# Expert visits with one large and one small place, in a two-layer hybrid decoder trunk

**Trace summary.** One profiled execution on the slowest core, in us unless ns is written; L12 is line 12 of the kernel. 1 busy time (PEld: TensorE's weight loads), 2 busy tenths in 40 slices (PEclk: granted clock), 3 DMA queues, 4 the chain that ended last, 5 costly groups with the idle time before them and its releaser, 6 DMA issues. The chain is left out here.

```text
span 1737.8 us, 24963 instructions
## 1 busy us (share of the span) xinstructions
PE 1555.8 (90%) x10512; PEld 764.6 (44%) x10512; DVE 613.7 (35%) x1115; ACT 384.0 (22%) x706; POOL 197.8 (11%) x218
## 2 busy tenths in 40 slices
PE   6999999978999599999929999989999849999991
PEld 3444444556544233333314444459996423333330
DVE  4312100158002413112257279446566151221124
ACT  1012111133201011211143166142232011111112
POOL 0000000024000100100120024111131010010002
PEclk9999999989999699999959999998999959999996
DMA  5425241020021899999552211000011079999965
GB/s 181 145 97 194 107 172 49 0 97 1 16 82 49 325 376 428 425 426 426 208 184 88 97 48 49 25 2 2 27 50 62 24 280 373 428 428 425 417 270 193
DMA packets 59858, 316.02 MB, mean 182 GB/s; under 512 B 5137, under 2 KB 5265, under 8 KB 47121
## 3 DMA queue, kind: packets, MB, share of 16 engines
q1 hardware_dynamic: 40912, 262.68, 37.6%
q0 software_dynamic: 10992, 38.28, 5.9%
q10 hardware_dynamic: 7888, 14.13, 2.3%
HBM read 307.21 MB, written 33.03 MB: 196 GB/s over the span
## 5 line engine op out<-in xcount | busy, mean ns | idle before, releaser
L1106 PE MATMUL bank<-arena 128*32 128x512 f32 x3072 | 337.6, 599 | 1.7 <-DVE arena L1229 1.7
L437 PE MATMUL bank<-arena 128*128 128x512 f32 x512 | 222.1, 593 | 0.0
L1106 PEld LDWEIGHTS bank<-arena 128*32 128x32 f32 x3072 | 99.9, 111 | 235.8 <-issue 235.8
L1399 PE MATMUL bank<-arena 128*128 128x512 f32 (+1 forms) x448 | 193.0, 602 | 1.4 <-ACT arena L1502 1.4
L1135 PE MATMUL bank<-arena 128*32 128x512 f32 x1536 | 171.4, 594 | 0.0
L1291 DVE TENSOR_TENSOR arena<-arena,bank 64x512 f32<-64x512 f32 x48 | 33.2, 691 | 387.0 <-ACT arena L1160 387.0
L437 PEld LDWEIGHTS bank<-arena 128*128 128x128 f32 x512 | 96.3, 190 | 117.5 <-issue 117.5
L1311 POOL DMA_INDIRECT arena<-token_rows,index x60 | 56.9, 948 | 764.6 <-DVE index L1225 752.4
L1399 PEld LDWEIGHTS bank<-arena 128*128 128x128 f32 (+1 forms) x448 | 83.5, 192 | 103.3 <-issue 98.2
L904 PE MATMUL bank<-arena 128*128 128x512 f32 x256 | 110.5, 593 | 1.7 <-ACT arena L920 1.7
L1135 PEld LDWEIGHTS bank<-arena 128*32 128x32 f32 x1536 | 46.6, 110 | 97.1 <-issue 95.7
(11 more groups left out here) (343 smaller groups left out, 1798.9 us busy)
## 6 DMA issues: line engine op xcount, KB each, us to landing
arena<-in_moe_w SPq DMA_DIRECT2D x108, 2048.0 KB
arena<-in_w_in_e SPq DMA_DIRECT2D x11, 2048.0 KB, 8.9
slot_rows<-zero POOLq DMA_DIRECT2D x27, 512.0 KB, 5.7
slot_rows<-arena ACTq DMA_DIRECT2D x64, 192.0 KB, 13.3
arena<-in_w_out_e SPq DMA_DIRECT2D x4, 2048.0 KB, 8.7
token_rows<-arena SPq DMA_DIRECT2D x8, 512.0 KB, 2.6
arena<-in_rw_wr SPq DMA_DIRECT2D x2, 2048.0 KB, 12.6
arena<-in_rw_wk SPq DMA_DIRECT2D x2, 2048.0 KB, 7.9
```

The lines of the kernel that those rows point to most:

```text
L437: mm = nc.tensor.matmul(bank[:, 0:width], ut[:, kk, m * P:(m + 1) * P], w[:, kk, 0:width], start=kk == 0, stop=kk == KD - 1)
L1106: mm = nc.tensor.matmul(bank[H[s]][band * BAND:(band + 1) * BAND, :], b["xt"][:, s, kk, half, e * BAND:(e + 1) * BAND], b["w13"][:, k, ban ...
L1399: mm = nc.tensor.matmul(t.bank[i % BANKS][0:rows, :], left, right, start=n == 0, stop=n == len(pairs) - 1)
```

**Starting point.**

| | us |
|---|---|
| median of 3 runs (lowest, highest) | 1742.61 (1740.88, 1743.69) |
| profiled execution, own time | 1739.66 |
| its span | 1737.8 |
| TensorE busy in the span | 1555.8 |
| VectorE, ScalarE, GpSimd busy | 613.7, 384.0, 197.8 |
| mean DMA rate in the span | 182 GB/s |

**Computes.**

```python
for e in range(MOE_EXPERTS):                        # 16
    he = jax.nn.silu(t @ w1[e]) * (t @ w3[e])       # 1024 -> 512
    out = out + combine[:, e:e + 1] * (he @ w2[e])  # 512 -> 1024
```

```
layer 0: 53 61 52 52 86 80 79 65 68 85 65 68 46 49 57 58
layer 1: 64 49 62 57 69 57 53 65 96 73 57 66 62 68 62 64
```

**Patch.** A visit now has one **large** place of 96 slots (steps 0, 1 and 2) and one **small** place of 64 (steps 0 and 1), which may belong to any two experts. An expert with up to 64 tokens is listed for a small place; one with 65 to 96 for a large one; one with more for large places and, for a rest of up to 64, a small one. The first 64 tokens of expert 0 always take the small place of visit 0. Small lists that are left over take free large places. The number of visits is the larger of the number of large lists and half of all lists, rounded up.

In the third step only 32 slots are left, and the four bands share its columns: 256 instead of 512 columns for each product, in both the first and second products. Weights are laid out by expert (not by pair), so a visit's twelve loads have 1 MB each. For visit 0 only the small place's weights are loaded at once; those of the large place follow when the table's first entries are known. x is gathered in three pieces: 128 and 64 half rows for the large place, 128 for the small. There are eight stores a visit, four of them 1 KB rows. VectorE works out the table in two parts, entries 0 and 1 first (`listed(0, 2)`, `begins(0, 2)`), the rest after visit 0's x.

The core of the diff (semaphores, constants and scratch tensors left out):

```diff
-SLOTS = STEPS * P // 4
-MAX_VISITS = 18
+SMALL, LARGE = 2 * P // 4, 3 * P // 4
+STORES = 8
+MAX_VISITS = 16
...
 @block.sync
             for j in range(4):
-                if j == 3:
-                    sp.wait_ge(s_x, STEPS * 16)
-                sp.dma_start(b["w13"][:, 2 * j:2 * j + 2], w13[0, j]).then_inc(s_w13[j], 16)
+                sp.dma_start(b["w13"][:, 1, 2 * j:2 * j + 2], w13[0, j]).then_inc(s_w13[j], 16)
...
             n = visits(sp)
+            first = expert(sp, 0, 0)
+            for j in range(4):
+                sp.dma_start(b["w13"][:, 0, 2 * j:2 * j + 2], w13[bass.ds(first, 1), j]...).then_inc(s_w13[j], 16)
...
+            sp.wait_ge(s_meta, 3)
             with sp.Fori(0, n) as i:
-                later = (pair + EXPERTS * i) != 0
+                both = [expert(sp, e, i + 1) for e in range(2)]
+                later = (n - i - 1) != 0
                 for j in range(4):
-                    sp.wait_ge(s_w13[j], 16)
                     if j < 3:
                         sp.wait_ge(s_used, 3 * i + j + 1)
                     else:
                         sp.wait_ge(s_h, STEPS * i + STEPS)
-                    sp.dma_start(b["w13"][:, 2 * j:2 * j + 2], w13[bass.ds(pair, 1), j]..., cond=later)
+                    for e in range(2):
+                        sp.dma_start(b["w13"][:, e, 2 * j:2 * j + 2], w13[bass.ds(both[e], 1), j]..., cond=later)
...
 @block.tensor
+                    for k in (2 * j, 2 * j + 1):
+                        half, kk = divmod(k, KD // 2)
+                        for band in range(4):
+                            mm = nc.tensor.matmul(bank[H[2]][band * BAND:(band + 1) * BAND, 0:FF // 2], b["xta"][:, kk, half, SMALL:LARGE],
+                                                  b["w13"][:, 0, k, band * FF // 2:(band + 1) * FF // 2], start=k == 0, stop=k == KD - 1)
...
+                    for k in range(2):
+                        for band in range(4):
+                            mm = nc.tensor.matmul(bank[Y[2]][band * BAND:(band + 1) * BAND, 0:QUARTER], b["ht2"][:, k, j, :],
+                                                  b["w2"][:, 0, 2 * j + k, band * QUARTER:(band + 1) * QUARTER], ...)
...
 @block.scalar
+                act.wait_ge(s_ye, STEPS + STEPS * i + STEPS)
+                for band in range(4):
+                    act.dma_start(large_rows[bass.ds(tail, BAND), band * QUARTER:(band + 1) * QUARTER],
+                                  b["y2"][band * BAND:(band + 1) * BAND, :]).then_inc(s_st, 16)
...
 @block.vector
+            listed(0, 2)
+            nc.vector.tensor_copy(meta_of[:, :, 0:2], of_visit[0:1, :, 0:2]).then_inc(s_meta, 1)
+            nc.vector.tensor_copy(t.meta[:, 0:1], n_all[0:1, :]).then_inc(s_meta, 1)
+            dve.wait_ge(s_turned_b, 1)
+            index_b()
...
+            begins(0, 2)
+            dve.wait_ge(s_meta, 2)
+            first_a = expert(dve, 0, 0)
+            ch.link(nc.vector.tensor_scalar(inside[:, 0, :], rank1[:, bass.ds(first_a, 1), :], begun[:, 0, 0:1], None, ALU.add))
+            ch.link(equal_slots(match_a, LARGE, inside[:, 0, :]))
+            ch.link(times_ids(match_a, LARGE))
+            sum_a()
...
+            listed(2, TABLE)
+            nc.vector.tensor_copy(meta_of[:, :, 2:TABLE], of_visit[0:1, :, 2:TABLE]).then_inc(s_meta, 1)
+            begins(2, TABLE)
```

More of the change, by code:

```diff
@@ L1070, in _, with turn_b @@
                              start=True, stop=True).then_inc(s_rank, 1)
[L1072 to L1079, removed]
+            def turn_b():
+                for half in range(2):
+                    mm = nc.tensor.matmul(bank[U01][half * PAIR:(half + 1) * PAIR, 0:1],
+                                          token_b[:, :], ones[:, 0:1], start=True, stop=True)
+                mm.then_inc(s_turned_b, 1)
@@ L1088, in _ @@
[L1088 to L1096, removed]
+            pe.wait_ge(s_tokens_b, 1)
+            turn_b()
+            pe.wait_ge(s_tokens_a, 1)
+            turn_a()
+            pe.wait_ge(s_xb, 16)
+            x_transposes(b["xb"], 1, P)
@@ L1127, in _ @@
                 for j in range(2):
[L1128 to L1131, removed]
+                    pe.wait_ge(s_w2[j], 32 * i + 32)
+                    for s in range(2):
                         for k in (2 * j, 2 * j + 1):
@@ L1255, in _ @@
-            ch.link(nc.vector.tensor_tensor(begun[:, :], begun[:, :], visit, ALU.subtract))
-            ch.link(nc.vector.tensor_scalar(begun[:, :], begun[:, :], float(SLOTS), None, ALU.mult))
-            n = visits(dve)
-            second = dve.value_load(t.meta[0:1, 2:3], min_val=0, max_val=EXPERTS // 2 - 1)
-            ch.link(nc.vector.tensor_scalar(inside[:, :, :], rank1[:, bass.ds(second * 2, 2), :], begun[:, 1:2], None, ALU.add))
-            slot_tokens(2)
-            for s in range(STEPS):
-                dve.wait_ge(s_xt, s + 1)
-                x_evacuation(s)
@@ new lines, in begins @@
+            def begins(first, last):
+                n = last - first
+                tab, tmp = b["table"][:, :, first:last, :], scaled[:, :, first:last, :]
+                ch.link(nc.vector.tensor_tensor(tmp, tab, wide(begin[:, :].unsqueeze(1).unsqueeze(1), P, 2, n, UNIT_LISTS), ALU.mult))
+                ch.link(nc.vector.tensor_reduce(begun[:, :, first:last], tmp, AX.X, ALU.add))
+                ch.link(nc.vector.tensor_tensor(begun[:, :, first:last], begun[:, :, first:last], start[:, :, first:last], ALU.add))
@@ new lines, in _ @@
+            ch.wait(counted)
+            step = ch.add(nc.vector.tensor_reduce(units[:, 0:EXPERTS], more[:, :, :], AX.X, ALU.add))
+            ch.wait(ranked)
+            matched = ch.add(equal_slots(match_b, SMALL, rank1[:, 0, :]))
+            ch.wait(step)
+            ch.link(nc.vector.scalar_tensor_tensor(out=thr, in0=units[:, 0:EXPERTS], scalar=float(LARGE), in1=const(C_HEAD, EXPERTS),
+                                                   op0=ALU.mult, op1=ALU.add))
+            step = ch.add(nc.vector.tensor_tensor(units[:, EXPERTS + 1:UNIT_LISTS], count, thr, ALU.is_gt))
@@ new lines, in _ @@
+            ch.wait(matched)
+            matched = ch.add(times_ids(match_b, SMALL))
+            ch.wait(step)
+            step = ch.add(nc.vector.tensor_tensor_scan(incl[:, :], const(C_ONES, UNIT_LISTS), units[:, :], 0.0, ALU.mult, ALU.add))
+            ch.wait(matched)
+            sum_b()
+            ch.wait(step)
+            step = ch.add(nc.vector.scalar_tensor_tensor(out=need[:, :], in0=n_large, scalar=2.0, in1=n_small, op0=ALU.mult, op1=ALU.max))
+            ch.add(nc.vector.tensor_scalar(at_list[:, 1, :], iota, n_large, None, ALU.add))
@@ new lines, in _ @@
+            second_b = expert(dve, 1, 1)
+            ch.link(nc.vector.tensor_scalar(inside[:, 1, :], rank1[:, bass.ds(second_b, 1), :], begun[:, 1, 1:2], None, ALU.add))
+            ch.link(equal_slots(match_b, SMALL, inside[:, 1, :]))
+            dve.wait_ge(s_turned_a, 1)
+            index_a()
+            ch.link(times_ids(match_b, SMALL))
+            sum_b()
+            second_a = expert(dve, 0, 1)
+            ch.link(nc.vector.tensor_scalar(inside[:, 0, :], rank1[:, bass.ds(second_a, 1), :], begun[:, 0, 1:2], None, ALU.add))
```

406 lines of the change are left out of this document (261 added, 145 removed).

**Forecast.** PE sets a visit (34.10 us) with DMA also full, and after the change DMA's 33.6 is the floor; -18.6 us in layer 0 and -16.7 in layer 1 take 1739.66 to 1704.4, plus 2.95 for the median: 1707, range 1687 to 1727.

**Effect.** New time over old: 0.978, so faster.

The kernel after takes **1703.97 us** (median of 4 runs, 1702.24 to 1707.82); the kernel before, timed beside it, 1743.15 (4 runs). The ratio is **0.978, 95% interval 0.977 to 0.980**: faster by some 39 us, where 1707 within 1687 to 1727 was forecast. The profiled run took 1702.24 us, its span is 1700.4, 37.4 less than before.

The account below looks back on a forecast made before the run.

Parts of the forecast that it names:

- the third step saves its full 5.25 us: Third step of each visit: 256 columns for 512 save 5.25 us, making PE's visit 29.6 us (34.10 before).
- DMA is the floor: Expert stages: seven visits' traffic needs 235 us in layer 0 and 237 in layer 1, whatever PE does.
- How PE waits: In each visit PE waits about 4 us for weights, about 1 us each between runs of 4.3; clock stays 2.4 GHz.
- the prediction's own signs of being wrong: Visit period near 30, no PE idle at 34.9, clock 0.50 inside visits, or a changed length of the 235 us stretch.
- Start of visit 0: Layer 0: x comes later, so PE's first product starts at 601, 5.5 us later than 595.48; same delay in layer 1.
- Release of the first part: Layer 0, visit 0: PE's first quarter is free at 607.5 and data flows at 608.5.
- Tail behind the last weight: End of each layer: half a second product, 4.5 us, and about 2 of lag after the last weight.
- Stores: End of each layer: eight store issues, of which four can't hide, cost +2 us (bounds 0 and +3).
- weight loads as the limit: Rival, third step: 256 columns take as long as 512, a layer gets +13.9 us, 1770 in all; chance 0.06.
- a clock at 0.50 in all first products: Rival, visits: waits throttle PE's clock, a visit takes 46.9 us, the kernel 1962; chance 0.04.
- DMA without a floor: Rival, expert stages: queues can exceed 426 GB/s, PE's 29.6 us a visit binds, 1687 in all; chance 0.10.
- a ninth visit: Rival, layer 1: one token more for expert 0 makes 17 lists, +33.6 us, 1740 in all; chance 0.02.

Follow-up runs that it names:

- e2: Kernel after with every product of the third step done twice, the second into PSUM that nobody reads: 1743.75 us (one run).
- e1: Kernel after with only half of each w2 load made from visit 1 on: 1672.2 us (one run).
- e3: Kernel before with the changed kernel's weight-load loop, which looks one visit ahead and isn't held behind the load before: 1742.11 us, ratio 1.000.
- e4: Kernel after, SP holding the third of the large place's first-product loads until visit 0's x has landed: 1702.09 us, ratio 0.978.
- e5: Kernel after with visit 0's large place loaded blind as expert 4, without waiting for the table: 1705.23 us, ratio 0.979.

**Why the prediction was right.**

By its own steps, against the measured values of the profiled run:

- **Visits stay 8, the third step saves its full 5.25 us.** Right: 29.27 us a visit without waits for a predicted 29.6. The 0.8 us for SiLU and product is the wait of 0.57 before L1161. e2 shows that nothing is gained without this step.
- **DMA is the floor, 235 and 237 us for seven visits.** Right: 608.85 to 845.35 is 236.5 in layer 0, 1420.32 to 1657.62 is 237.3 in layer 1, and e1 takes the floor away. The balance in it (more packets, fewer rows) held as a sum: 88.00 MB in 90.6% of 236 us are 412 GB/s, below the 417 that was taken for packets of 8 KB, and gathers and stores fell from 12.1% to 10.5%.
- **How PE waits.** Wrong, though it cost little. PE waits 12.2 and 11.9 us a layer for weights, where some 4 in each of seven visits were told: no visit waits before the fifth, since DMA is ahead till then; after it 2.0 to 3.8 us fall in a visit, and most in one piece of up to 2.9 us, not "about 1 us each". Two of the prediction's own signs of being wrong came with it: visits of 29.27 us, three in a layer (though DMA is a floor, as e1 shows), and a clock of 0.50 inside visits. The clock fell once in layer 0 and twice in layer 1, each time for the first products behind a wait (5.13 us for 3.64 at 830.51), at 1.5 to 1.7 us a time. A wait of 2.53 us before a part of 4.7 did it at 830.51, and one of 2.53 at 797.16 did not; in layer 1 one of 1.99 did it at 1542.24, and one of 2.86 at 1609.32 did not. The page that the prediction weighed (the Trainium skill, TensorE: Matmul & The Clock Gate, HAM oscillation) tells of a loop whose matmuls are shorter than its DMA waits and that is throttled again at each of them. Here every wait was shorter than the part behind it, and the clock fell in some visits all the same.
- **Start of visit 0.** The forecast of 601 was met (601.01) with two errors that cancel. The chain from the ranks to the first product takes 21.5 us for 17.7 before, +3.8 where +5.5 was worked out: the table is there after 4.3 us (5.2 predicted) and the last gather is issued after 12.7 (15.2), but x then takes 6.5 us to its transposes (5 from issue to landing). And the ranks come 1.7 us later than in the earlier trace rows: the router's products, which nothing in the change touches, ran at the lower clock, 3.64 us for 1.92. That is luck, for in e3, a variant of the kernel before, they take 3.64 as well. In layer 1 the chain is only 3.5 us longer. The router's products in layer 0, before, then after:

```profile
566.95 1.92 PE L1055 MATMUL bank<-arena,router 128*32 128x512 f32 x16 [1.05 <-PEq L868]
```

```profile
566.96 3.64 PE L1086 MATMUL bank<-arena,router 128*32 128x512 f32 x16 [1.05 <-PEq L877]
```

- **Release of the first part.** Right: 607.41 and 608.85 for 607.5 and 608.5.
- **Tail behind the last weight.** 7.5 and 7.6 us for 6.5.
- **Stores.** The term of +2 us a layer was wrong: from PE's end to the first gather of the next stage it took 9.28 us before and 9.35 after. The first four issues take 1.96 us for 2.33, the other four end at 857.2, and the first gather begins at 862.25.

The sum is close in part by luck. PE's end in layer 0 was forecast 20.6 us earlier and came 17.7 earlier: the start was met, and 0.35 us were lost up to the first released data, 1.5 in the stretch and 1.05 in the tail. The +2 a layer for stores, which should have taken that to 18.6, did not come either, and 1.1 us less went by between the stages, for which no step stood. In layer 1 18.7 us were forecast for PE's end and 18.7 came, with a start 2.0 us earlier than forecast and as much lost behind it. Together that is 37.5 against 35.3.

Of the rivals, weight loads as the limit, a clock at 0.50 in all first products, DMA without a floor and a ninth visit did not come. The condition for the first was mis-sized. By the prediction's own sum PE ends layer 0 at 603.2 and eight visits, so it is the later of the two bounds (850.0) once a visit takes over 30.9 us, that is once the third step saves under some 4 us of its 5.25, not 1.7. In the run, PE would have had the same end without any wait at 31.5 us a visit (632.20 to 852.9 in seven), so the saving counted from e2's 33.81 us down to 31.5, and not further to 29.27.

The chance of the placement effect stood nowhere in the prediction. It didn't decide here, since the kernel before has such a slow stretch in the scan as well (a gap of 2.5 us, then 10.2 us at 0.50, and as long in e3). But it moved equal work by some 6 us down and 2.5 up, more than several terms of the sum.

**What to carry to other kernels.**

Where two resources are full at once, work out what each needs over a whole stage. Speeding one of them up gains only until the other sets the time; from there on, what is left to win lies in how early that other one starts and in what runs behind its last piece. Then look for time in which the bounding resource is idle; an edit that moves this idle time to another place, as e4 and e5 did, wins nothing. And before a difference of a few us is put down to an edit, compare the stages that the edit doesn't touch.

**What was not expected of the hardware.**

What looks like a fetch of instructions (one packet of 16 KB on the instruction queue; the 48 of a run hold 0.79 MB) shows as idle time of PE with the releaser "issue", 0.8 to 2.5 us long, at a place that the number of instructions in front decides; with the clock behind it, the same work took some 6 us less or 2.5 more. And dummy products of constants in a wait for x bring the first part of a stage to full clock: 3.64 us for 5.53.
